# Expert outputs leave PSUM through ScalarE, and GpSimd multiplies them by the block's gate row

### What is the reference?

```python
def expert_block(args):
    xb, e = args
    u = xb @ w1[e] + b1[e]
    glu = jnp.minimum(u[:, ::2], SWIGLU_LIMIT)
    lin = jnp.clip(u[:, 1::2], -SWIGLU_LIMIT, SWIGLU_LIMIT)
    a = glu * jax.nn.sigmoid(SWIGLU_ALPHA * glu) * (lin + 1.0)
    return a @ w2[e] + b2[e]
y = jnp.zeros((T + 1, D), jnp.float32).at[row_tok].add(yb.astype(jnp.float32) * row_gate[:, None])
x = x + gt_f[:, None, :] * moe(h, ...)
```

### Which lines change?

DVE no longer makes `ye`. ACT copies each bank from PSUM to `ye`, scaled by the slot's gate, the first behind `high(27)` and the second behind `high(29)`. POOL multiplies the whole `ye` (128x1024) in place by the gate row, behind `pool_aim`, and the scatter waits for that. ACT computes a sigmoid of one column that nobody reads at the head of each unit.

```diff
--- before.py
+++ after.py
@@ -1857,15 +1857,6 @@
-    def dve_y(self, ve, u, m):
-        B = self.B
-        if m == 0:
-            ve.wait_ge(self.scattered, u * 16 + 16)
-        ve.wait_ge(self.used, u * PER + (PER - 1 + m))
-        self.nc.vector.scalar_tensor_tensor(B["ye"][:, m * 512:(m + 1) * 512], self.K.ps[:, 6 + m, :],
-                                            B["gate_u"][:, bass.ds(u, 1)], B["gates_f"][:, m * 512:(m + 1) * 512],
-                                            ALU.mult, ALU.mult).then_inc(self.y_ready, 1)
@@ -1923,8 +1914,6 @@ dve_unit
         low(26)
-        self.dve_y(ve, u, 0)
-        self.dve_y(ve, u, 1)
         if ahead:
             self.dve_pick(ve, u + 2)
         low(28)
@@ -1954,10 +1943,16 @@
+    def pool_gate(self, po, u):
+
+        po.wait_ge(self.y_ready, u * 2 + 4)
+        self.nc.gpsimd.tensor_tensor(self.B["ye"][:, :], self.B["ye"][:, :], self.B["gates_f"], ALU.mult)\
+            .then_inc(self.gated, 1)
+
     def pool_scatter(self, po, u):
 
         po.wait_ge(self.aimed, u + 2)
-        po.wait_ge(self.y_ready, u * 2 + 4)
+        po.wait_ge(self.gated, u + 1)
         po.sem_inc(self.scattering, 1)
@@ -1968,6 +1963,7 @@ pool_unit
         self.pool_aim(po, u)
+        self.pool_gate(po, u)
         self.pool_scatter(po, u)
@@ -1975,6 +1971,14 @@
+    def act_y(self, sc, u, m):
+        if m == 0:
+            sc.wait_ge(self.scattered, u * 16 + 16)
+        sc.wait_ge(self.used, u * PER + (PER - 1 + m))
+        sc.sem_inc(self.y_due, 1)
+        self.nc.scalar.activation(self.B["ye"][:, m * 512:(m + 1) * 512], self.K.ps[:, 6 + m, :], ACT.Copy,
+                                  scale=self.B["gate_u"][:, bass.ds(u, 1)]).then_inc(self.y_ready, 1)
@@ -1993,6 +1997,7 @@ act_unit
+        nc.scalar.activation(B["unused"], self.K.ones[:, 0:1], ACT.Sigmoid)
         high(6, 7, 8, 9)
         sigmoid(0)
@@ -2008,7 +2013,10 @@
         if ahead:
             self.act_xe(sc, u + 1)
-        high(25, 26, 27, 28, 29)
+        high(25, 26, 27)
+        self.act_y(sc, u, 0)
+        high(28, 29)
+        self.act_y(sc, u, 1)
@@ -2104,6 +2112,7 @@
+             "unused": slots[:, 7:8],
```

More of the change, by code:

```diff
@@ L1785, in __init__ @@
         self.a_turned, self.aT_high, self.aT = n_("a_turned"), n_("aT_high"), n_("aT")
-        self.y_ready = n_("y_ready")
+        self.y_ready, self.gated, self.y_due = n_("y_ready"), n_("gated"), n_("y_due")
         self.landed = [n_(f"landed{i}") for i in range(RING)]
```

### What does the profiler show before the change?

One profiled execution on the slowest core, in us unless ns is written; L12 is line 12 of the kernel. 1 busy time (PEld: TensorE's weight loads), 2 busy tenths in 40 slices (PEclk: granted clock), 3 DMA queues, 4 the chain that ended last, 5 costly groups with the idle time before them and its releaser, 6 DMA issues. The chain is left out here.

```text
span 3806.2 us, 55617 instructions
## 1 busy us (share of the span) xinstructions
PE 3442.5 (90%) x20889; PEld 2771.6 (73%) x20889; DVE 2091.9 (55%) x2469; ACT 1784.0 (47%) x2285; POOL 1078.0 (28%) x435
## 2 busy tenths in 40 slices
PE   6989999969999999999999697899998876779997
PEld 4877777647787878787887473678877755668876
DVE  3320211259999999999999226411241254256665
ACT  3222333137887878787887334322332242033333
POOL 1334233202323323232322230234442300024443
PEclk9999999979999999999999898799999976789999
DMA  8223433249999999999999426123222200013221
GB/s 268 80 67 95 138 112 120 78 156 367 359 372 364 365 369 362 374 359 375 360 369 365 144 92 265 34 80 98 94 94 67 90 7 5 6 47 100 98 85 45
DMA packets 245432, 696.84 MB, mean 183 GB/s; under 512 B 17846, under 2 KB 149802, under 8 KB 186652
## 3 DMA queue, kind: packets, MB, share of 16 engines
q1 hardware_dynamic: 234956, 657.73, 46.8%
q0 software_dynamic: 9936, 36.18, 3.6%
q10 hardware_dynamic: 384, 0.65, 0.0%
HBM read 668.73 MB, written 30.23 MB: 184 GB/s over the span
## 5 line engine op out<-in xcount | busy, mean ns | idle before, releaser
L311 POOL TENSOR_TENSOR split_w<-ring,split_w 128x1024 fp32r<-128x1024 f32 (+1 forms) x294 | 698.7, 2377 | 1742.8 <-ACT split_w L306 1596.8
L1811 DVE TENSOR_TENSOR moe_low<-ring,moe_high 128x2048 fp32r<-128x2048 f32 x408 | 928.6, 2283 | 40.6 <-ACT moe_high L1802 40.5
L1802 ACT ACTIVATE moe_high<-ring 128x1024 fp32r<-128x1024 f32 x810 | 818.2, 1058 | 87.4 <-PE psum L2053 86.8
L306 ACT ACTIVATE split_w<-ring 128x1024 fp32r<-128x1024 f32 (+1 forms) x294 | 304.7, 1036 | 1041.0 <-PE psum L376 654.6
L2049 PE MATMUL psum<-moe_high,moe_xe 128*128 128x512 f32 x2176 | 585.9, 391 | 0.0
L2049 PEld LDWEIGHTS psum<-moe_high,moe_xe 128*128 128x128 f32 x2176 | 409.5, 188 | 84.9
L1962 POOL DMA_INDIRECT moe_y_rows<-moe_ye,moe_target x34 | 197.4, 5806 | 703.5 <-DVE moe_ye L1866 703.5
L376 PE MATMUL psum<-pair,split_w 128*128 128x512 f32 x1584 | 365.9, 394 | 11.9 <-PEq L128 5.4
L376 PEld LDWEIGHTS psum<-pair,split_w 128*128 128x128 f32 x1584 | 301.5, 191 | 75.6 <-issue 8.0
L376 PE MATMUL psum<-b_pair,split_w 128*128 128x512 f32 x1440 | 339.0, 397 | 14.5 <-PEq L840 8.8
L2053 PE MATMUL psum<-moe_low,moe_xe 128*128 128x512 f32 x1088 | 336.5, 390 | 0.0
(11 more groups left out here) (589 smaller groups left out, 4379.5 us busy)
## 6 DMA issues: line engine op xcount, KB each, us to landing
ring<-in_w_experts SPq DMA_DIRECT2D x408, 1024.0 KB, 7.2
ring<-in_w_mod SPq DMA_DIRECT2D x48, 1024.0 KB, 5.2
ring<-in_w_in SPq DMA_DIRECT2D x39, 1024.0 KB, 5.3
ring<-in_w_up SPq DMA_DIRECT2D x33, 1024.0 KB, 5.1
ring<-in_w_in SPq DMA_DIRECT2D x44, 512.0 KB, 5.2
ring<-in_w_down SPq DMA_DIRECT2D x20, 1024.0 KB, 5.0
ring<-in_w_gate SPq DMA_DIRECT2D x11, 1024.0 KB, 5.3
ring<-in_w_out SPq DMA_DIRECT2D x8, 1024.0 KB, 5.2
```

The source lines that it names most:

```text
L306: self.nc.scalar.activation(high, raw, ACT.Copy).then_inc(self.K.rounded, 1)
L311: self.nc.gpsimd.tensor_tensor(low, raw, high.bitcast(F32), ALU.subtract).then_inc(self.K.split, 1)
L1802: self.nc.scalar.activation(self.B["high"][:, j % HALVES, :], self.raw(j), ACT.Copy).then_inc(self.high, 1)
L1811: self.nc.vector.tensor_tensor(flat("low"), self.K.ring[:, self.ring_slot(j // 2), :], flat("high").bitcast(F32), ALU.subtract).then_inc(s ...
```

### How fast was the old version?

| | |
|---|---|
| median of three runs | 3797.06 us |
| profiled execution | 3808.02 us, span 3806.2 us |
| busy in the span: PE, DVE, ACT, POOL | 90%, 55%, 47%, 28% |
| expert stage | about 850 to 2103 us of the span |

### What was predicted before the run?

DVE's order was taken to set the expert stage's period, PE following within a microsecond. 33 passes x 0.15 us = 5.0, plus a 2.4 us tail, made 7.4 us slower: 3804.5 us, range 3778 to 3826.

### What happened to the run time?

New time over old: 1.0016, so close to no change.

The changed kernel takes 3803.56 us (median of 12 runs, 3797.75 to 3806.93); the kernel before takes 3797.53 beside it (12 runs, 3791.20 to 3801.52). The ratio is 1.0016, 95% interval 1.0008 to 1.0023: 6.0 us slower. 1.0 lies outside the interval, yet the difference is within the 0.2% that the prediction counted as the same. The forecast was 3804.5. The profiled execution of the changed kernel took 3806.93 us, span 3805.1.

What follows compares the result with a forecast made beforehand.

Steps and rivals of the forecast that it cites:

- The bound: Expert stage: DVE's order of work sets the period, and PE follows within a microsecond.
- Hold-up of `low(28)`: POOL's multiplication, two SBUF inputs, delays DVE's two-input low(28), which really begins 0.65 us later than before.
- the 0.15 that the forecast allowed: Per pass, lateness of ACT's copies or POOL in us, taken as the middle of 0 to 0.29.
- The branch in which DVE comes first: low(28) starts ahead of POOL's multiplication, low(6) begins later instead; low(10) shifts by 0.22 us.
- The table load: ACT's second load per unit, 1.28 us ahead of the sigmoid, goes; worth only the 0.65 us DVE waited before low(10).
- The shift: Delay of low(10), measured from low(24), moving the whole period one for one: 0.15 us a pass, 33 passes, 5.0 us.
- The tail: Behind the last unit nothing overlaps, so POOL's multiplication makes the last scatter end later: 2.4 us once.
- PE's stalls: PE waits about twice a unit, 0.9 us in all; the stall at the second column block's transposition was to stay.
- Scatter and keep: POOL's instructions behind the multiplication: both end 0.65 us later, as DVE's lows do, with no new wait.
- Rival (b): Slower: POOL's chain of multiplication, scatter, keep delays DVE's stage about 1 us a pass; 3820 to 3837 us, chance 0.17.
- (a): POOL's work holds nothing up, low(10) starts 0.95 us earlier, both PE stalls go; 3769 us, chance 0.12.
- (c): The small sigmoid doesn't remove ACT's second table load, so the 0.65 us wait returns; 3826 us, chance 0.05.

### Why was the prediction right?

**The bound** was read rightly: DVE's order, with PE a microsecond behind. Take the delay away, and PE is busy without a gap.

**Hold-up of `low(28)`**: right, in mechanism and size. The copy of bank 7 began 5.51 us behind `low(24)`; 5.35 was the earliest (1323.31 - 1317.96). That is the 0.15 that the forecast allowed, and it arose at the first copy, 3.02 us behind `low(24)` where the high had stood 2.87 behind it. DVE asked 6.41 behind `low(24)`, as reckoned, and `low(28)` ended 2.28 behind a point 0.13 ahead of POOL's end (forecast 0.15). The branch in which DVE comes first occurs too, in two of the 33 passes without the small sigmoid: `low(6)` is held up instead, and the pass is as long (38.10 us). The Trainium skill (page SBUF — State Buffer, section "SBUF: two separate sides") has the pair of ports that the two engines share held for the whole instruction; for these two instructions the trace agrees but for the 0.13.

**The table load**: right that the load goes and that the wait of DVE is all it frees. Its worth is a little more than the row's 0.65: the stage and `low(10)` also overlap by 0.07 when nothing waits between them, so 0.72 (`L1845` to `low(10)` was 0.86, is 0.14). The experiment with it alone gives 0.65 a pass; there PE waits in every pass, and why it is not 0.72 was not tried.

**The shift** is what remains of the two, and it was taken too large, because the gain was taken too small. The clamp is 13.03 - 12.21 = 0.82 us later behind `low(24)` than before (1328.70 - 1315.67 against 1330.17 - 1317.96, ends of the pair), less 0.72: 0.10 in this pass, 0.07 in the mean of the 32, where 0.80 less 0.65 made 0.15. So 2.3 us, not 5.0. The two terms are some 26 and 23 us in the loop, and what is left of them hangs on a few hundredths in each; the middle of 0 to 0.29 was a choice.

**The tail** was mis-sized: 3.3 us, not 2.4. POOL's part was right, 2.41 from the end of ACT's copy on. The rest is the hold-up in the last unit, which nothing pays for: there `low(10)` waited for nothing before either. It stood 16.53 us behind the last L1851 row and is 17.35 behind it, 0.82 later:

```profile
2077.02 2.28 DVE L1811 TENSOR_TENSOR moe_low<-ring,moe_high 128x2048 fp32r<-128x2048 f32 x1
```

before, and after:

```profile
2077.25 2.28 DVE L1811 TENSOR_TENSOR moe_low<-ring,moe_high 128x2048 fp32r<-128x2048 f32 x1
```

The forecast gave all 33 hold-ups the gain and forgot that the last, at the head of the 34th unit, has the cost alone. The two errors cancel in part: 2.3 + 3.3 = 5.6 against 7.4, and 6.0 in the medians. How near the total came is in part luck.

**PE's stalls**: the second of a unit was to stay where it was. It moved to the first transposition (0.23 us, for `multiply(0)`), since clamp and multiplication are late themselves while only `low(10)` was made up for. In all PE loses about as much: a pass is 1.02 us longer than the 36.25 of PE alone, and was 0.95 longer before.

**Scatter and keep**: no new wait, as forecast, but for another reason. The scatter takes 2.84 us instead of 5.93 and keep ends at 1328.75, before `low(8)`; it begins while `low(28)` still runs and ends 1.47 behind the end of `low(28)` (1326.50), so by the rows it gets its turn ahead of `low(6)`; that was not tried by itself. Before, the scatter ended as far behind `low(6)`: 1.46 (1331.63 - 1330.17), not the 1.58 that the prediction read from the same rows. Rival (b) was further off than reckoned.

**The rivals**: (a), forecast at 3769, is the kernel without the multiplication, 3769.2, though that one lacks the 2.4 us tail that (a) counts; (c), 3826, is the one without the small sigmoid, 3828.5. Each was priced within 3 us. The two-input subtraction held up beside POOL spoke against (a), and the highs without a load against (c).

### What carries over to other kernels?

Before work is given to GpSimd, look at which VectorE instructions stand beside it: with two inputs in SBUF on both sides one stood still here for nearly the other's length, and the order of the two, a matter of hundredths, decided which. Put the GpSimd work where VectorE reads PSUM, or ask for it while a long VectorE instruction is already under way and slack follows. And a change of several edits should be taken apart: here one edit alone gains 18 us and another costs 34.

### What did the runs show of the hardware that was not expected?

- A GpSimd instruction with one input in SBUF holds a two-input VectorE instruction up far less than one with two: 0.53 us beside a span of 2.79, against 2.14 beside 2.41. The Trainium skill (page SBUF — State Buffer, section "SBUF: two separate sides") lets whichever starts first keep the ports for its whole instruction; that fits the second of these and not the first. Why was not tried.
- GpSimd is held up as VectorE is: its 1.29 us became 3.44 where it asked together with `low(26)` and that went first.
- The scatter takes 1.58 us alone behind the last unit, and in the loop 2.84 after, about 3.6 without the multiplication and 5.93 before. What stays the same is its end: in these loops it comes 1.47 to 1.49 us behind the end of a low part of DVE that stood beside it.
